# Layer-norm bias passes spread out, sub-norm sums in another bank, later roundings, in a three-layer network on one core

### What is the reference?

```python
def apply_rope(x, cos, sin, rot):
    ...
    x1, x2, rest = x[..., :half], x[..., half:rot], x[..., rot:]
    return jnp.concatenate([x1 * c - x2 * s, x2 * c + x1 * s, rest], axis=-1)

def layer_norm(x, g, b):
    mu = jnp.mean(xf, axis=-1, keepdims=True)
    var = jnp.mean(jnp.square(xf - mu), axis=-1, keepdims=True)
    y = (xf - mu) * lax.rsqrt(var + LN_EPS)
    return (y * g.astype(jnp.float32) + b.astype(jnp.float32)).astype(x.dtype)

def mixer_c(...):
    q, k = apply_rope(...), apply_rope(...)
    o = diff_attention(q, k, v, lam)
    o = rms_norm(o, subln, LN_EPS) * (1.0 - lambda_init)   # the sub-norm, per head
    return o.reshape(B, S, C_MIX).astype(x.dtype) @ w_out

# second_block, for i in (0, 1):
        x = layer_norm(ALPHA * x + y, ln_mix_g[i], ln_mix_b[i])
        f = conv_ffn(x, ffn_w_gate[i], ffn_w_up[i], ffn_conv_w[i], ffn_conv_b[i], ffn_w_down[i])
        x = layer_norm(ALPHA * x + f, ln_ffn_g[i], ln_ffn_b[i])
        x = x + jax.nn.sigmoid(x @ ple_w_gate[i]) * (p[i] @ ple_w_proj[i])
```

### What was edited?

Five edits. The eight bias passes after each of the four layer norms are queued 12, 18, ... 54 products later. In mixer C each head's sub-norm sums go to bank 7, the bank of the values' product that they follow, and no longer to bank 5 or 6. The rest of the last head's output is taken by VectorE and no longer by GpSimd. In mixers AB and C the rotations of the first q and k use banks 5 and 6; those of all later ones have their rounding queued two products after the rotation. In the first block the rounding of weights stays on VectorE until after the last scan.

```diff
@@ -359,13 +359,20 @@
     p.add("constants")
 
 
-    def rotate(key, src, src_after, dst_op, dst_i, dst_home, dst_free, matrix, s0, s1, first_bank=(0, 2)):
+    def rotate(key, src, src_after, dst_op, dst_i, dst_home, dst_free, matrix, s0, s1, first_bank=(0, 2), wait=0):
+
         b, before = p.bank(*first_bank, ("rot_add", *key))
         p.add("rotate", *key, bank=b, buf=(src, s0, s1), before=src_after, before_bank=before,
               before_tmp=p.take(s0, ("rot_add", *key)) + p.take(s1, ("hi", dst_op, dst_i), ("lo", dst_op, dst_i)),
               arg=(matrix, dst_op, dst_i))
         p.free[src] = (("swapped", *key), ("rot_cos", *key))
-        p.split(dst_op, dst_i, dst_home, s1, (("rot_add", *key),), dst_free)
+
+        def rounding():
+            p.split(dst_op, dst_i, dst_home, s1, (("rot_add", *key),), dst_free)
+        if wait:
+            p.later(wait, rounding)
+        else:
+            rounding()
 
     def head_values(key, src, src_after, parts, free, first_bank=(0, 2)):
 
@@ -569,7 +576,6 @@
         bank_g = got[0]
         if n >= 1:
             p.add("input_scale", n - 1, n=n - 1)
-    p.add("round_by", arg="act")
     gl_in(KT - 1, bank_g)
     scan(KT - 2)
     split_hr(KT - 2)
@@ -582,6 +588,7 @@
     gate_a(4)
     scan(KT - 1)
     split_hr(KT - 1)
+    p.add("round_by", arg="act")
     for n in (6, 1, 3, 5, 7):
         gate_a(n)
     p.outputs([("w_rnn_proj", "w_rnn_proj", n) for n in range(KT)], "hr", ALL_K, h, merge,
@@ -736,7 +743,7 @@
             if kind != "v":
                 p.later(3, lambda s=s, kind=kind: rotate(
                     (prefix, n, kind), s, (("turn_in", prefix, n, kind),), prefix + kind, n, dst[kind == "k"], dst_free,
-                    "swap_rot", s0, s1()))
+                    "swap_rot", s0, s1(), (0, 2) if n else (5, 7), 2 if n else 0))
             yield
 
     def qkv_mixture(u):
@@ -956,7 +963,7 @@
                     center(k + 2)
         p.add("rest_ln", ln, KT - 1, n=KT - 1, buf=dst[KT - 1], arg=op)
         for k in range(KT):
-            p.add("shift_ln", ln, k, n=k, arg=op)
+            p.later(12 + 6 * k, lambda k=k: p.add("shift_ln", ln, k, n=k, arg=op))
             p.x_now[k] = ("x", ln, k)
             p.free[X[k]] = ()
 
@@ -1079,11 +1086,11 @@
         mom = Moment(("sub", hh), [m[5]])
 
         def norm():
-            mom.root(p.bank(5, 7, ("log", mom.norm)), 1.0 / P, LN_EPS, frees=(("sub_scaled", hh),))
+            mom.root((7, p.this_bank(7, ("log", mom.norm))), 1.0 / P, LN_EPS, frees=(("sub_scaled", hh),))
 
             def scale():
                 p.add("sub_scale", hh, n=hh, buf=m[4], tmp=m[5], before=(("rstd", mom.norm),))
-                p.split("c_att", hh, a[hh], m[4], (("sub_scaled", hh),), (("tile", "c_w_out", 7),))
+                p.split("c_att", hh, a[hh], m[4], (("sub_scaled", hh),), (("tile", "c_w_out", 7),), lo="dve" if hh == C_HEADS - 1 else "pool")
                 p.free[m[4]] = (("hi", "c_att", hh), ("lo", "c_att", hh))
             p.later(5, scale)
```

### What did one profiled run look like?

One profiled execution on the slowest core, in us unless ns is written; L12 is line 12 of the kernel. 1 busy time (PEld: TensorE's weight loads), 2 busy tenths in 40 slices (PEclk: granted clock), 3 DMA queues, 4 the chain that ended last, 5 costly groups with the idle time before them and its releaser, 6 DMA issues.

```text
span 2507.2 us, 27232 instructions
## 1 busy us (share of the span) xinstructions
PE 2364.5 (94%) x10316; PEld 1863.3 (74%) x10316; DVE 1308.1 (52%) x2094; ACT 1053.9 (42%) x1687; POOL 627.4 (25%) x347
## 2 busy tenths in 40 slices
PE   5889998999999999997899999999899999999998
PEld 3657786878888886775677888887666667888886
DVE  4667375244444444557756454455466646444454
ACT  4444267343323344445445333235445555323234
POOL 5332345540000055332330000014544440000022
PEclk9999999999999999998999999999999999999999
DMA  4111222333233332120012333322211112333231
GB/s 136 43 34 51 76 84 76 109 97 105 95 95 109 94 99 76 42 64 26 30 49 81 105 97 101 100 93 71 81 51 45 57 53 82 104 98 97 92 98 67
DMA packets 56721, 198.29 MB, mean 79 GB/s; under 512 B 6416, under 2 KB 6928, under 8 KB 56592
## 3 DMA queue, kind: packets, MB, share of 16 engines
q1 hardware_dynamic: 55296, 194.28, 24.8%
q10 hardware_dynamic: 1296, 2.27, 0.2%
HBM read 194.43 MB, written 2.10 MB: 78 GB/s over the span
## 4 chain that ended last, share of the span: by engine, by line
PE 70%; DVE 15%; ACT 9%; issue 3%; POOL 3%; DMA 0%; DVEq 0%; ACTq 0%; POOLq 0%
PE bank L1237 22%; PE bank L1239 22%; PE bank L1238 22%; PE bank L1243 2%; DVE stats_sb L1760 1%; ACT w_hi L1382 1%; DVE pt_lo L1584 1%; POOL w_lo L1895 1%; ACT t_tiles L1432 1%; DVE t_tiles L1769 1%; ACT pt_hi L1407 1%; POOL m_tiles L1937 1%; DVE t_tiles L1640 1%; ACT qk_hi L1407 1%; PE bank L1283 1%
## 5 line engine op out<-in xcount | busy, mean ns | idle before, releaser
L1237 PE MATMUL bank<-a_hi,w_hi 128*128 128x512 f32 x1512 | 617.2, 408 | 32.3 <-POOL a_lo L1924 17.2
L1238 PE MATMUL bank<-a_lo,w_hi 128*128 128x512 f32 x1512 | 596.6, 395 | 0.0
L1239 PE MATMUL bank<-a_hi,w_lo 128*128 128x512 f32 x1512 | 595.8, 394 | 0.0
L1237 PE MATMUL bank<-h_hi,w_hi 128*128 128x512 f32 x1296 | 518.6, 400 | 7.2 <-DVE h_lo L1825 3.5
L1895 POOL TENSOR_TENSOR w_lo<-w_raw,w_hi 128x1024 fp32r<-128x1024 f32 x163 | 392.0, 2409 | 531.8 <-ACT w_hi L1382 481.7
L1238 PE MATMUL bank<-h_lo,w_hi 128*128 128x512 f32 x1296 | 507.1, 391 | 0.0
L1239 PE MATMUL bank<-h_hi,w_lo 128*128 128x512 f32 x1296 | 507.0, 391 | 0.0
L1382 ACT ACTIVATE w_hi<-w_raw 128x1024 fp32r<-128x1024 f32 x339 | 355.2, 1051 | 320.5 <-PE bank L1239 303.8
L1565 DVE TENSOR_TENSOR w_lo<-w_raw,w_hi 128x1024 fp32r<-128x1024 f32 x196 | 244.4, 1249 | 240.7 <-ACT w_hi L1382 240.7
L1237 PEld LDWEIGHTS bank<-a_hi,w_hi 128*128 128x128 f32 x1512 | 289.0, 191 | 108.0 <-issue 41.8
L1239 PEld LDWEIGHTS bank<-a_hi,w_lo 128*128 128x128 f32 x1512 | 288.2, 191 | 61.9
(11 more groups left out here) (291 smaller groups left out, 2681.0 us busy)
## 6 DMA issues: line engine op xcount, KB each, us to landing
w_raw<-in_weights SPq DMA_DIRECT2D x359, 512.0 KB, 3.5
x_resid<-in_x ACTq DMA_DIRECT2D x8, 256.0 KB, 9.4
out<-x_resid SPq DMA_DIRECT2D x8, 256.0 KB, 2.0
m_tiles<-in_p SPq DMA_DIRECT2D x6, 256.0 KB, 3.6
mats<-in_mats SPq DMA_DIRECT2D x1, 320.0 KB, 8.2
cos_sb<-in_rope SPq DMA_DIRECT2D x1, 256.0 KB, 9.0
sin_sb<-in_rope SPq DMA_DIRECT2D x1, 256.0 KB, 9.9
t_tiles<-in_positions SPq DMA_DIRECT2D x1, 256.0 KB, 3.8
```

The lines of the kernel that those rows point to most:

```text
L1237: pe.matmul(out, w_parts[0], x_parts[0], start=start, stop=False)
L1238: pe.matmul(out, w_parts[0], x_parts[1], start=False, stop=False)
L1239: return pe.matmul(out, w_parts[1], x_parts[0], start=False, stop=stop)
```

### How long did it take before?

| | before |
|---|---|
| median of 3 runs | 2510.2 us (2509.38 to 2510.64) |
| the profiled execution: time, span | 2508.5 us, 2507.2 us |
| TensorE matmul busy | 2364.5 us, 94% |
| VectorE, ScalarE, GpSimd busy | 1308.1, 1053.9, 627.4 us |
| TensorE granted clock, mean | 0.98 |
| granted clock 1724 to 1728, 1728 to 1732, 1732 to 1736 us | 1.00, 0.70, 0.87 |
| granted clock 1750 to 2000 us (mixer C mostly) | 0.97 |

### What happened to the run time?

Faster: a run takes 0.74% less time than it did.

The kernel with the change takes 2489.5 us in the median (2488.36 to 2492.23, four runs) against 2509.8 us before (2506.5 to 2510.64): a ratio of 0.9926, 95% interval 0.9913 to 0.9938, so about 19 us less. In the profiled executions the span is 2488.1 us where it was 2507.2.

What follows compares the result with a forecast made beforehand. TensorE, running 94% of the span with an in-order queue, was taken as the bound, through its waits and clock. Terms 9 + 6 + 5 + 1 + 2 = 23 us, taken as 19, gave 2491 us, 8 in 10 between 2479 and 2502.

Steps and rivals of the forecast that it cites:

- layer norms: At the layer norms, bias passes queued later let weight rounding start 5 us earlier; 7.3 us of waits plus clock, counted 9 us.
- sums' bank: In mixer C's sub-norms, sums in bank 7 spare transposes five waits for ScalarE's logarithm, 10.1 us; counted 6 us.
- first rotations: In mixers AB and C, two free banks spare k's rotation waiting for q's, 3.2 us each; counted 5 us.
- last head: Its rest on GpSimd holds the output product for some of 4.6 us; 2 us go.
- later roundings: In mixers AB and C, ScalarE does logarithm and evacuations first, not behind a rotation; 0 to 3 us, counted 1.
- Weights rounded on VectorE a little longer: In the first block, VectorE gets about three weight chunks more; near zero either way.

### Why the prediction's time was right and one of its reasons wrong

The forecast was 2491 us, faster; measured were 2489.5 us. The layer norms were sized rightly. The saving in mixer C had another cause than the one named, and part of it is clock. The terms for the sums' bank, the first rotations and the last head, 13 of the 23 us counted, brought nothing or next to nothing, so that the total was met is partly luck.

**Main cause.** Two of the five edits make the whole saving: the rotations' roundings queued two products later, and the bias passes spread out. With these two alone the kernel took 2490.8 us (ratio to the kernel before 0.9921, the whole change 0.9926); the whole change with only the later roundings undone took 2504.7 us (0.9986). The larger part lies in mixer C: between its first and last scores the three traces with the later roundings take 217.6 to 219.7 us, the five without them 231.6 to 234.9 us (table below). The reason lies in the order of ScalarE's queue. The rounding of a rotated q or k stood in ScalarE's queue directly behind the rotation, whose sum VectorE makes from GpSimd's cosine product; the sum came late, once behind 2.39 us of a weight chunk's rest on GpSimd, once behind softmax work on VectorE. ScalarE stood idle for such sums 67.5 us in 16 waits of the stretch, and the logarithm of the sub-norm, exponentials and the evacuation of a transpose stood behind it. Queued two products later, the rounding finds the sum done in about half of the cases: 22.5 us in 8 waits with that edit alone.

One such place in mixer C before (timeline: start, duration, idle before; L1283 makes the sums, L1415 their logarithm, L1243 the transposes):

```profile
1862.70 0.68 ACT L1493 ACTIVATE m_tiles<-bank,stats_sb 128x512 f32<-128x512 f32 x1
...
1862.79 1.02 PE L1283 MATMUL bank<-m_tiles,mats 128*128 128x512 f32 x2
...
1867.09 0.63 ACT L1407 ACTIVATE qk_hi<-rstd_sb 128x512 fp32r<-128x512 f32 x1 [3.62 <-DVE rstd_sb L1622]
1867.62 0.67 ACT L1415 ACTIVATE m_tiles<-bank,small 128x512 f32<-128x512 f32 x1
...
1868.35 0.66 PE L1243 MATMUL bank<-mats,m_tiles 128*128 128x128 f32 x4 [2.00 <-ACT m_tiles L1415]
...
1868.86 0.58 ACT L1407 ACTIVATE pt_hi<-bank 128x512 fp32r<-128x512 f32 x1
```

and with the later roundings alone (the lines stand six further down):

```profile
1861.79 0.20 ACT L1499 ACTIVATION_READ_ACCUMULATOR m_tiles<-bank,stats_sb 128x1 f32 x1
1861.92 0.69 ACT L1421 ACTIVATE m_tiles<-bank,small 128x512 f32<-128x512 f32 x1
...
1863.19 0.58 ACT L1413 ACTIVATE pt_hi<-bank 128x512 fp32r<-128x512 f32 x1
...
1865.61 0.63 ACT L1413 ACTIVATE qk_hi<-rstd_sb 128x512 fp32r<-128x512 f32 x1 [1.84 <-DVE rstd_sb L1628]
...
1866.23 0.66 PE L1249 MATMUL bank<-mats,t_tiles 128*128 128x128 f32 x4 [0.69 <-DVE pt_lo L1590]
```

Before, the sums were made by 1863.8 us, but the logarithm begins at 1867.62, behind the rounding; TensorE's transposes waited 2.00 us for it and 0.57 us more for the evacuation behind it. With the edit the logarithm (L1421) begins at once behind the exponential, at 1861.92, and the transposes wait 0.69 us. The Trainium skill, Trainium Architecture — The Big Picture, section Inside one NeuronCore, says that every engine has an instruction stream of its own and meets the others only through semaphores; these rows agree, and add what it means for ScalarE, that one entry that waits 3.62 us delays all behind it.

How much of it is waiting and how much is clock the eight traces tell (us; "idle" is the stretch less TensorE's busy time; each stretch has 948 to 951 matmuls, and the clock is the one granted in it):

| kernel | mixer C, first to last scores | TensorE busy | idle | clock | TensorE idle, whole span |
|---|---|---|---|---|---|
| before | 231.6 | 211.1 | 20.5 | 0.96 | 142.7 |
| sums' bank alone | 232.1 | 210.0 | 22.1 | 0.96 | 144.2 |
| first rotations' banks alone | 234.6 | 214.1 | 20.5 | 0.95 | 142.1 |
| bias passes alone | 233.3 | 212.8 | 20.5 | 0.96 | 133.9 |
| all but the later roundings | 234.9 | 212.7 | 22.2 | 0.95 | 136.8 |
| later roundings alone | 217.6 | 204.9 | 12.7 | 0.99 | 131.3 |
| later roundings and bias passes | 218.5 | 205.7 | 12.8 | 0.98 | 127.0 |
| whole change | 219.7 | 206.8 | 12.9 | 0.98 | 126.3 |

So the later roundings take 7.7 to 9.3 us of waiting out of mixer C, kernel against kernel without them, and as many matmuls take 5.9 to 7.1 us less at a higher granted clock. The clock was higher in all three traces with fewer waits. That the waits had lowered it is likely, but no run shows it apart from them.

**The failed step: "the sums take bank 5 or 6, and the next transposes wait until ScalarE has taken the logarithm: 10.1 us", with 6 us counted for moving the sums to bank 7, which is free there.** The row named the releaser rightly, but the logarithm itself was late, because it stood behind the rotation's rounding. With the bank moved alone the time was 2513.2 us (ratio 1.0010), and the transposes' 10.1 us turned into waits for the bank's evacuation (4.1 before, 14.1 us then). With the roundings moved alone the wait for the logarithm was gone while the sums kept their banks. So the term was 0. The later roundings were to let ScalarE do the logarithm and the evacuations first and not stand behind a rotation: the right mechanism, counted as 1 us and not joined to the 10.1 us of waits that it explains. They were worth 7.5 us alone, 10 beside the bias passes (2501.2 to 2490.8 us) and 15 beside the other four edits.

**Layer norms, 9 us counted.** Right. With the bias passes spread alone the kernel took 2501.2 us against 2509.0; its trace has 8.7 us less around the four layer norms, 7.4 of it idle time of TensorE and 1.3 busy time. Waits for rounded weights were 7.3 us and fell to 0.6 us in the whole change. Behind the wait of 2.74 us the granted clock was 0.70, part of the time the lower of its two levels (1.2 for 2.4 GHz), and matmuls started 0.44 us apart (1729.48, 1729.92) where they had started 0.23 us apart; with the wait gone the same 4 us had a clock of 1.00. The Trainium skill, TensorE: Matmul & The Clock Gate, part 1 (section Wait — 56ns, not 53.3ns?), gives 426.7 ns from start to start at 512 columns at the lower level and about 215.7 ns at the full one; the trace agrees with the first and lies some 10 ns above the second.

**First rotations, 5 us counted for two free banks, so that k's rotation need not wait for q's.** Wrong: nothing. The two waits of 3.2 us for q's rotation went, but each was replaced. In mixer C the first scores need k, and they wait 4.1 us for its rest where they had waited 0.5; in mixer AB a wait of 3.3 us for an evacuation on ScalarE stands in its place. With those banks alone the kernel took 2514.3 us, ratio 1.0021; TensorE was idle as long as before (142.1 for 142.7 us) and busy 6.9 us longer, at a clock of 0.977 for 0.980. A wait of TensorE that goes only counts if what it held back is not itself the next thing waited for.

**Last head, 2 us counted for its rest on VectorE.** Next to nothing is seen: TensorE waited 4.6 us for GpSimd's rests at the end of mixer C; after the change it is 3.0 us for GpSimd's and 2.3 us for VectorE's. From the last scores to the next layer norm TensorE is idle 5.9 us for 6.4, and the stretch is 64.8 us for 64.1. **Weights rounded on VectorE a little longer, 0 counted.** From the first block's first convolution to the first evacuation of mixer AB it is 653.6 us before and 653.4 after. Neither was run alone.

**Why the sum was still near.** For bank 7, the first banks and the later roundings 12 us of waits were counted (6 + 5 + 1), and mixer C gave 11.9 us; the likeness is luck. The 11.9 us are 7.6 us of waiting and 4.3 us of faster matmuls, which the forecast did not count there, and they come from the edit that had been given 1 us. The waits that hung on the logarithm were real and did go; only the edit that removes them was taken for another. The sum of 23 us was also lowered to 19 by judgement; 13 of the 23 did not come, and the later roundings brought about as much more than their 1. Over the whole span TensorE's idle time fell by 16.4 us, of the 19 us gained.

**Open.** Why the roundings save 7.5 us alone in the median and 15 us beside the other four edits. In the traces the stretch of mixer C shrinks by much the same in both (14.0 and 15.2 us). But with them alone four of six times lay near 2502 and two near 2492 us, at mean clocks of 0.979 to 0.980 and of 0.982 to 0.983, and only one of the faster two has a trace. That the difference is the clock granted in some stretch is likely but not shown. Nor is it shown why the clock is lower with the first banks alone, or how much of the gain comes from the roundings' rests, which moved in GpSimd's queue with them.

### What carries over to other kernels?

When a wait names a releaser, look at what the releaser's own engine waited for just before: if an in-order engine stood behind another instruction, every buffer that it frees is late, and another buffer only renames the wait, as it did here (10.1 us under one name, 10.0 under the other). Queue an instruction whose input comes over two other engines a few steps later than its data could be ready, so that ready work of the same engine goes first; spread a burst of passes that nobody needs soon behind those that TensorE needs next. Where the clock scatters, compare TensorE's idle time in a stretch beside the stretch's length: in mixer C it was 12.7 to 12.9 us in the three traces with the later roundings and 20.5 to 22.2 us in the five without.

### What did the runs show that was not expected?

Moving the sums to a free bank made the kernel no faster at all: 10.1 us of waits came back as 10.0 us under another name (4.1 to 14.1). The first rotations' banks alone left TensorE's idle time as it was and made the kernel 0.2% slower, by matmuls at a lower granted clock.

The granted clock scatters in mixer AB: from 1090 to 1330 us it was 0.93 before and 0.91 in the kernel after, with nearly the same waits, and the stretch from AB's first evacuation to the first layer norm took 363.8 to 369.2 us over the eight traces, 367.5 against 364.3 with the sums' bank alone, which touches nothing there. A difference of 5 us in one trace's stretch is therefore not a finding by itself; that of mixer C, 11.9 us or more between any trace with the later roundings and any without, is.
